# Hybrid decoder trunk on eight cores: the gated state's product behind the next chunk's taps on VectorE

## The edit

In units after the first, the product G * B into yb leaves the end of tail2(c) and is issued behind taps_x(c + 1), ahead of conv_a(c + 1). For the last chunk it comes behind the add of the down projection, at the end of the loop. The first unit keeps its order. The waits that stood before the product move with it.

```diff
                 def tail2(c):
                     i = N8 + c
-                    G, A, B = Gb(U, c), Ab(U, c), Bb(U, c)
+                    A, B = Ab(U, c), Bb(U, c)
...
                     v.tensor_tensor_scan(B[:, 0:n], A[:, 0:n], B[:, 0:n],
                                          0.0 if g == 0 else car_h[:, c:c + 1], ALU.mult, ALU.add).then_inc(v_H, 1)
+
+                def gated(c):
+                    i = N8 + c
+                    G, B = Gb(U, c), Bb(U, c)
                     v.wait_ge(v_H, i + 1)
                     if last:
                         v.wait_ge(v_Bs, 8 * l + c + 1)
                     v.wait_ge(a_gelu, i + 1)
                     v.tensor_tensor(yb[:, c, HALO:HALO + n2], G[:, 0:n2], B[:, 0:n2], ALU.mult).then_inc(v_yb, 1)
...
                         tail2(c)
+                        gated(c)
                 else:
                     for c in range(DC):
                         taps_x(c)
+                        if c > 0:
+                            gated(c - 1)
                         conv_a(c)
                         tail1(c)
                         tail2(c)
...
                             down_add(U - 1, c if c < SKIP else c - 1, 3, xd0 + ndown(c))
+                    gated(DC - 1)
```

## What the kernel has to compute

```python
hn = _rmsnorm(x, norm_mix)
gB, gC, ha, xr, gr, merge = split(hn @ w_in)          # 5 x 1024 and 2 x 1024 columns
conv_a = causal_dwconv3(gC * ha)                      # mixer A
y_a = (gB * conv_a) @ w_a_out
xc = causal_dwconv4(xr) + conv_b_b                    # mixer B: "taps"
r, i = sigmoid(xc @ rg_w_a + rg_b_a), sigmoid(xc @ rg_w_x + rg_b_x)   # block diagonal
a = exp(-8 * r * softplus(-lam))
b = sqrt(1 - a * a) * (i * xc)
hs[t] = a[t] * hs[t - 1] + b[t]                       # scan over time
y_b = (gelu(gr) * hs) @ w_b_out                       # gelu(gr) * hs: the product that moves
x = x + (sigmoid(mA) * y_a + sigmoid(mB) * y_b) @ w_o
# then: x = x + (silu(conv3(hf @ ffn_w_up)) * (hf @ ffn_w_gate)) @ ffn_w_down
```

## Where the time went without the edit

| what | value |
|---|---|
| time, median of 3 (range) | 4344.88 us (4343.54 to 4555.32) |
| profiled execution: time, span of the slowest core | 4341.13 us, 4339.6 us |
| TensorE busy | 4245.1 us (98%) |
| VectorE busy | 2579.1 us (59%) |
| ScalarE busy | 1959.5 us (45%) |
| GpSimd busy | 406.9 us (9%) |
| mean granted TensorE clock, cores | 0.997 to 0.998 |
| the product (VectorE, L973), all but four of the first unit | 92 of 0.880 us mean |
| VectorE's taps (L913) | 288 of 0.937 us mean |

### Profiler output for the unedited kernel

One profiled execution on the slowest core, in us unless ns is written; L12 is line 12 of the kernel. 1 busy time (PEld: TensorE's weight loads), 2 busy tenths in 40 slices (PEclk: granted clock), 3 DMA queues, 4 the chain that ended last, 5 costly groups with the idle time before them and its releaser, 6 DMA issues.

```text
span 4339.6 us, 75211 instructions; the slowest of 8 cores (4333.8 to 4339.6 us)
## 1 busy us (share of the span) xinstructions
PE 4245.1 (98%) x28704; PEld 2779.6 (64%) x28704; DVE 2579.1 (59%) x3270; ACT 1959.5 (45%) x2334; POOL 406.9 (9%) x900
## 2 busy tenths in 40 slices
PE   6999999999999999999999999999999999999997
PEld 3666666666666666666666666666666666666665
DVE  4556556647646655665664664665566566466463
ACT  4535534633633543453463363354355246336432
POOL 1100101100000000110000010111000001011100
PEclk9999999999999999999999999999999999999998
DMA  7765666666665666666666565566675666556666
GB/s 164 114 114 100 114 115 109 106 117 109 122 110 102 114 109 114 107 113 114 124 108 111 104 119 105 108 107 120 114 124 104 114 109 107 107 104 117 109 114 134
DMA packets 84160, 491.14 MB, mean 113 GB/s; under 512 B 12320, under 2 KB 23584, under 8 KB 39072
## 3 DMA queue, kind: packets, MB, share of 16 engines
q0 software_dynamic: 64512, 461.40, 60.8%
q1 hardware_dynamic: 19152, 24.51, 2.3%
q10 hardware_dynamic: 144, 0.43, 0.0%
HBM read 937.46 MB, written 12.97 MB: 219 GB/s over the span
## 4 chain that ended last, share of the span: by engine, by line
PE 89%; DVE 4%; ACT 3%; issue 2%; DMA 1%; DVEq 0%; ACTq 0%; POOL 0%; SPq 0%; POOLq 0%
PE psa L250 89%; DVE w L913 2%; ACT L566 1%; DVE w L967 1%; DMA x_sb<-xT 1%; ACT w L680 1%; ACT w L670 0%; DVE w L960 0%; DMA wmem<-W1r 0%; DVE x_sb L891 0%; DMA wmem<-W2r 0%; DVE x_sb L874 0%; ACT w L653 0%; DVE X L1043 0%; DVE X L868 0%
## 5 line engine op out<-in xcount | busy, mean ns | idle before, releaser
L250 PE MATMUL psa<-X,wmem 128*128 128x346 bf16 (+3 forms) x23808 | 3540.3, 310 | 21.2 <-DVE w L918 6.5
L250 PEld LDWEIGHTS psa<-X,wmem 128*128 128x128 bf16 x23808 | 2301.2, 97 | 1239.4 <-issue 38.9
L250 PE MATMUL psa<-zz,wmem 128*128 128x346 bf16 (+1 forms) x4224 | 641.5, 311 | 0.0
L250 PEld LDWEIGHTS psa<-zz,wmem 128*128 128x128 bf16 x4224 | 413.3, 98 | 209.3 <-issue 0.2
L789 ACT ACTIVATE w<-w 128x692 f32<-128x692 f32 (+1 forms) x264 | 206.2, 781 | 616.0 <-DVE w L1082 387.2
L566 ACT ACT_TABLE_LOAD x326 | 418.3, 1283 | 7.4 <-PEq L40 1.5
L1079 DVE SCALAR_TENSOR_TENSOR w<-psa,vecs_sb,w 128x692 f32<-128x692 f32 (+1 forms) x264 | 247.9, 939 | 178.5 <-ACT w L802 178.1
L1069 DVE TENSOR_TENSOR zz<-w,psa 128x692 bf16<-128x692 f32 (+1 forms) x264 | 231.4, 877 | 185.3 <-ACT w L789 184.5
L802 ACT ACTIVATE w<-psa,vecs_sb 128x692 f32<-128x692 f32 (+1 forms) x264 | 245.4, 930 | 162.4 <-PE psa L250 160.1
L1022 DVE TENSOR_TENSOR w<-w,psa 128x692 f32<-128x692 f32 (+1 forms) x96 | 84.2, 877 | 382.6 <-PE psa L250 382.4
L913 DVE SCALAR_TENSOR_TENSOR w<-psa,vecs_sb,w 128x692 f32<-128x692 f32 (+1 forms) x288 | 269.7, 937 | 50.8 <-ACT w L612 29.2
(11 more groups left out here) (109 smaller groups left out, 2388.3 us busy)
## 6 DMA issues: line engine op xcount, KB each, us to landing
wmem<-W5r POOLq DMA_DIRECT2D x132, 1024.0 KB, 9.3
wmem<-W1r POOLq DMA_DIRECT2D x96, 1280.0 KB, 12.0
wmem<-W2r POOLq DMA_DIRECT2D x96, 1024.0 KB, 9.3
wmem<-W6r POOLq DMA_DIRECT2D x96, 704.0 KB, 9.5
wmem<-W3r POOLq DMA_DIRECT2D x24, 1024.0 KB, 9.2
x_sb<-xT SPq DMA_DIRECT2D x2, 2768.0 KB, 30.3
yT<-x_sb SPq DMA_DIRECT2D x4, 1384.0 KB, 10.3
x_sb<-xT SPq DMA_DIRECT2D x4, 696.0 KB, 30.4
```

The source lines that it names most:

```text
L250: ins = t.matmul(psa[:, bank, 0:n], ws[k], xs[k], start=(start and k == 0), stop=(stop and k == len(ws) - 1))
```

## On the chip

About level: a run takes 0.42% less time than it did.

The changed kernel takes 4325.07 us (median of 6), and its ratio to the kernel before is 0.9958, with a 95% interval of 0.9946 to 0.9971: about 18 us less, where 10 us had been forecast. The ratio is of undisturbed executions of both kernels; some executions of either were disturbed by the chip (the longest took 5095.61 us). The profiled execution's slowest core spans 4324.5 us against 4339.6 us, and all eight cores are shorter. These 15.1 us are of one execution each, and TensorE's waits in the first unit alone, where nothing was changed, differ by up to 6 us from core to core.

What follows compares the result with a forecast made beforehand. The prediction took TensorE, busy for 98% of the span, to bound the kernel. Waits of 12.5 us less 2 to 3 us gave about 10 us: 4344.9 - 10 = 4335 us, range 4329 to 4343 us.

Steps and rivals of the forecast that it cites:

- Which chunks: Later units' mixers: TensorE waits for VectorE's taps in 22 places, two per unit; in an ordinary chunk nothing gained or lost.
- The price of the waits: TensorE's idle for VectorE's taps: 6.5 us in the last group's units, 6.0 us in the others, 12.5 us in all.
- What the product held up: VectorE between scan and add: moving the 0.88 us product ends the taps some 0.88 us earlier, exceeding TensorE's 0.43 us idle.
- The new wait for GELU: Last group: GELU may hold TensorE for 0.2 to 0.4 us in each of 8 chunks, 2 us in all.
- The likeliest slower outcome: Mixer A's convolution and GELU start a product later, TensorE waits ahead of the down projection: 22 times 0.88 us, 4364 us.

## Afterwards

### Why the prediction was right about the place of the gain and wrong about its size

**The main cause.** The change makes the kernel 0.42% faster (ratio 0.9958, 0.9946 to 0.9971), because TensorE's matmuls start 18.4 us less late in the 22 short chunks: 23.3 us before, 4.9 us after, summed from what each interval between two starts has beyond the usual 0.147 us. These are the two chunks of each later unit that TensorE reaches after only half of a down projection. Moving the product in these alone gave 0.9959, and moving it in all the other chunks gave 1.0002. Around a short chunk runs a ring in which each step comes behind the one before, because it waits for it or because its engine's order says so: scan, product, add of the down projection, the three taps, TensorE's projection gB and its gate blocks, tanh, exp, square root and the next scan. It took 16.4 to 16.9 us in nearly all short chunks (16.51 us in one followed row by row), while TensorE's own work in that time, 106 matmuls of 0.147 us, is 15.6 us. The product left this ring, and the taps started 1.08 us sooner in it, which leaves an estimated 15.4 us of the 16.51 us, less than TensorE's own work.

**Which chunks: right.** The prediction gave gains only to the 22 places where VectorE's taps come late, and none to the ordinary chunks. The ratios 0.9959 and 1.0002 confirm it. It put the waits into the chunks that carry the half down projections (3 and 4); they stand in the chunks behind these (4 and 5), which changes nothing in the sum.

**The price of the waits: wrong, the step that failed.** The prediction took the idle that the profile shows before TensorE where it waits for VectorE's taps, 6.5 + 6.0 = 12.5 us, as all that could be won. The starts of the matmuls say 23.3 us. Two things were missing:

- Each of the 22 waits for the taps was 0.163 us longer than shown, 3.6 us in all, since the profile draws a matmul 0.310 us long when the next one can start 0.147 us after it. That makes 16.1 us.
- A second wait in each of these chunks was left out, ahead of the projection gr, for VectorE's add of the down projection, 7.3 us in 22 places. Nearly all of these waits are 0.25 to 0.41 us, and only 2.3 us of idle was shown for them. With the product put behind the add instead of behind the taps, all of them vanished and the kernel took 0.9985 of its time before (0.9975 to 0.9995), 6.5 us less.

The Trainium skill, Perfetto Trace Analysis, section Identifying the Most-Contended Engine, says that the busy share of TensorE's matmuls is not a good measure of how close a kernel is to the engine's limit, because matmuls are pipelined. This trace agrees: 98% busy stood there before and after, and the same 28704 matmuls counted as 4.9 us less busy after the change, because part of their waits had been drawn as busy.

**What the product held up: too small.** The prediction let the taps come 0.88 us sooner, the product's own duration. The first tap's start moved by 1.08 us relative to the scan's start, since the product needs the scan's result and started 0.17 us behind its end, and the add, which does not need it, starts ahead of the scan's shown end. With the product behind the add, where the same instructions are only in another order, the chain from scan to taps was 0.29 us shorter than before.

The Trainium skill, VectorE: DVE Perf Modes, section The DRAIN you can't avoid, says of a row of eight copies on VectorE that a semaphore after each one cost nothing extra. Here waiting for the instruction just ahead did cost something: behind a scan the next instruction started 1.79 us behind the scan's start when dependent and 1.53 us when independent. The measurement decides for this pair. Different operations follow in the two cases, so the dependence is the likely but not the only possible reason of the 0.26 us. The taps point the same way: before the change, in the short chunks of the first two groups, a tap, which needs the tap ahead of it, started 1.04 to 1.05 us behind that one, and mixer A's first product, which needs none of them, started 0.86 us behind the last.

**The new wait for GELU: right in kind, too small.** The prediction took 2 to 3 us off for TensorE waiting for GELU ahead of the down projection, mostly in the last group. It is 4.0 us in 16 places, 3.1 us of them in the last group's 8 chunks, and 0.9 us are left ahead of gB in 5 places. GELU follows mixer A's first product, which came only 0.29 us sooner in the ring, while the taps came 1.08 us sooner. With the product placed behind mixer A's first product, the wait for GELU was 0.2 us and the kernel took 0.9949 of its time before (0.9930 to 0.9967).

**The sum again.** The prediction's 12.5 - 2 to 3 = 10 us should have been 23.3 - 4.9 = 18.4 us, and 18.2 us were measured. The two errors point in opposite directions: the waits were priced 10.8 us too low, and what stays of waiting 2 to 3 us too low. The likeliest slower outcome, mixer A starting a whole product later, did not come, since VectorE ran without a break there and started it 0.29 us sooner.

### What to carry to other kernels

Where TensorE waits often and briefly, price the waits by the starts of its matmuls, not by shown idle: here 14.8 us of shown idle stood for 23.3 us. Look for the whole ring of engines and ask which instruction on it nobody in the ring needs; it pays to move that one only where the ring is longer than TensorE's work, and a good place for it is an idle time of its own engine: here that left late starts of 1.9 us instead of 4.9 us, though the two times alone do not tell the places apart. Directly behind a long instruction put one that does not need its result, if there is one ready; here that made the chain from scan to taps 0.29 us shorter.

### What was not expected of the hardware

- An add that does not use the scan's result started 1.53 us behind the start of a scan shown as 1.61 us long; a product that uses it started 1.79 us behind.
- A wait of TensorE of 0.28 us, between two groups of matmuls, left no idle in the profile's rows: 64 matmuls were one block of 9.91 us with it and of 9.63 us without it. A matmul is drawn 0.310 us long where the next can start after 0.147 us.
